# Remaking the head of the expert stage: squares by halves, router on two column tiles, rows of experts 0 and 1 made on PE, norm weight applied at the transposes

## The chip, the cores and the metric

The kernel runs on one core of one Trainium2 chip. The metric is the device time of one execution in microseconds (us). Engines: PE (TensorE), DVE (VectorE), ACT (ScalarE), POOL (GpSimd), SP (SyncE, which here only issues DMAs).

## What is computed

Two layers over 512 tokens of width 1024, fp32. Layer 0 mixes with RWKV-7 and causal pooling, layer 1 with differential attention. Both end with the same mixture of experts, which this change is about:

```python
hn = _rmsnorm(x, norm_ffn[layer], RMS_EPS)
x = x + _hier_moe(hn, ...)
# _hier_moe: top-1 of 4 groups, then top-2 of its 8 experts (32 experts in all)
p_grp = jax.nn.softmax(xf @ w_group + b_group, axis=-1)
g_idx = jnp.argmax(p_grp, axis=-1)
e_logits = (xf @ w_expert + b_expert).reshape(-1, 4, 8)
top_v, top_i = lax.top_k(e_in, 2)
wts = jax.nn.softmax(top_v, axis=-1) * g_w
# each expert: (silu(x @ w_gate[e]) * (x @ w_up[e])) @ w_down[e], D 1024, hidden 512
```

The final output is RMS-normed once more.

## The kernel before

Tokens lie on partitions: `x_sb` is [128, 4 tiles, 1024]. The norm before the experts is n = 1 (layer 0) and n = 3 (layer 1). The order on every engine is the order of its code; engines meet at semaphores.

**Head of the expert stage.** DVE adds the output projection to `x_sb` in eight pieces, first half of the columns first (L1505). PE turns the raw rows chunk by chunk (`norm_transposes`, L719): 8 chunks of 4 transposes, into banks 0 to 3, and DVE (even chunks, L1302) and ACT (odd, L1872) copy them out times the norm weight, into `hnT`. Then PE runs the router, 8 matmuls of 36 by 512 (L986). ACT squares whole rows with a running sum (L1852) after its copies, POOL makes the inverse root `rstd` (L2211, L2212). DVE normalises the rows into `hn` (L1284: x times rstd times the weight row `g_row`), ahead of its router work. ACT copies the logits (L1876), PE turns them back (L990), and DVE runs some forty small operations (L1539 to L1610): group, two experts, one-hot choices in `hot16` (L1567), which PE sums into ranks (L997 to L1000), and from these the slots (`slot_ix`, L1589). An expert has 64 slots (TB) in the DRAM tensor `expert_rows`; what does not fit goes to extra blocks.

**Dispatch.** POOL scatters the normed rows by eight indirect DMAs of 128 rows (L2275), 4.2 MB. ACT waits for all eight, then loads two experts' rows at a time (`load_rows`, L2068, 0.5 MB).

**Expert loop.** Per expert: PE turns the 64 rows (`block_transposes`, L1006 a matmul, L1008 seven transposes), ACT copies them (`block_copy`, L2032), PE runs gate and up side by side on two column tiles (L1015, L1016), ACT takes a tanh (L2029), DVE makes the hidden values (L1613, L1616), PE turns them (L1021, L1023), ACT copies (L2035), PE runs down (L1029), ACT and DVE split the result into two parts (L2038, L1619), PE spreads it over tokens (L1037) and DVE adds it (L1628). In PE's order: gate and up of e, half of combine e-2, turn of e+1, down of e-1, hidden turn of e, rest of combine.

**Weights.** One expert has 6.3 MB: gate, up and down of 2 MB, each loaded in two halves by SP (L606) into two sets of buffers. The loads of experts 0 and 1 are issued before the stage. Those of expert e wait for e-2: the first halves of gate and up until PE is through half of its gate and up (`s_uph`), the second halves until it is through all (`s_up`), those of down for `s_dnh` and `s_down`:

```python
sp.wait_ge((s_up if k < 2 else s_down) if second else (s_uph if k < 2 else s_dnh), EXPERTS * l + e - 1)
```

Loads on one queue go in order, so a waiting load holds those behind it.

## Time and profile before

| | us |
|---|---|
| median of 3 runs | 1803.88 (1798.02 to 1806.32) |
| profiled execution, its own time | 1792.8 |
| span of that execution | 1791.2 |
| layer 0: last residual add ends, first gate matmul of expert 0 | 362.51, 410.09 |
| layer 1: the same | 1216.55, 1263.4 |
| mean granted clock of PE | 0.948 |
| DMA, mean over the span | 271 GB/s |
| slots ready to first dispatch, layers 0 and 1 | 0.98, 0.34 |
| block turned to next gate matmuls, in the loop | 5.5 |

A line of the busy view gives, for a stretch, each engine's busy time, the granted PE clock (1.00 is 2.4 GHz, 0.50 is 1.2) and the load of the DMA engines. The chain of waits follows the work that ended last back to what released it; a DMA in it means that everything behind it waited for that transfer. A group's mean is over its instructions, and where neighbours overlap their starts lie closer than the mean.

### The profile page before, as it was taken

The page shows a single profiled execution, that of the slowest core. Times are in us where ns is not written, and L with a number is a line of the kernel's source. Part 1 is how long each engine was busy: PE and PEld are TensorE (multiplying, and loading weights), DVE is VectorE, ACT ScalarE, POOL GpSimd, SP SyncE. Part 2 cuts the span into 40 slices and gives each one's busy share as a digit, 9 for nine tenths or more (in the row PEclk, how much of TensorE's full clock was granted, in tenths as well). Part 3 has the DMA queues.
Part 4 walks back from the last instruction along what each step waited for, and adds up shares of the span by engine and source line. Part 5 has one row for each costly group of instructions (what it writes and reads, how often), then busy time and mean ns, then how long its engine had stood idle before and what let it go on. Part 6 is the DMA issues. An engine that isn't in the chain of part 4 may idle for free.

```text
span 1791.2 us, 28375 instructions
## 1 busy us (share of the span) xinstructions
PE 1602.3 (89%) x10904; PEld 908.9 (51%) x10904; DVE 895.5 (50%) x1238; ACT 404.1 (23%) x837; POOL 166.2 (9%) x184
## 2 busy tenths in 40 slices
PE   6997879948999999999979998895899999999995
PEld 5675866723444444444457775572344444444442
DVE  3365353452555555554644446635155555545564
ACT  4642112221111111111132235531111111111111
POOL 3463221320000000000010001102000000000000
PEclk9999999978999999999979998897899999999997
DMA  8711000547999999999921230016799999999993
GB/s 261 278 48 60 4 3 18 231 163 304 420 421 422 421 421 421 422 421 421 413 71 49 94 141 1 1 48 255 302 420 422 421 422 422 422 422 421 421 379 151
DMA packets 94744, 486.23 MB, mean 271 GB/s; under 512 B 19757, under 2 KB 21293, under 8 KB 43630
## 3 DMA queue, kind: packets, MB, share of 16 engines
q1 hardware_dynamic: 82222, 452.07, 62.1%
q10 hardware_dynamic: 9632, 18.16, 2.7%
q0 software_dynamic: 2816, 14.94, 2.1%
q8 instruction: 55, 0.90, 0.2%
q14 instruction: 19, 0.16, 0.0%
HBM read 462.34 MB, written 22.81 MB: 271 GB/s over the span
## 4 chain that ended last, share of the span: by engine, by line
PE 62%; DMA 20%; DVE 9%; ACT 2%; issue 2%; POOL 2%; SPq 2%; DVEq 0%; POOLq 0%; ACTq 0%; PEldq 0%
PE bank_pair L1015 18%; DMA second_slot<-in_moe_w_up 18%; PE bank_pair L751 15%; PE bank_pair L1029 8%; PE bank_pair L1037 5%; PE bank_pair L733 3%; PE bank_pair L1008 2%; PE bank_pair L1021 1%; SPq L673 1%; PE bank_pair L1228 1%; DVE stat L1757 1%; DMA scratch<-expert_rows 1%; POOL expert_rows L2275 1%; PE bank_pair L1248 1%; PE bank_pair L1006 1%
## 5 line engine op out<-in xcount | busy, mean ns | idle before, releaser
L1628 DVE SCALAR_TENSOR_TENSOR x_sb<-bank_pair,scratch,x_sb 128x1024 f32<-128x1024 f32 x260 | 321.9, 1279 | 17.7 <-PE bank_pair L1037 15.0
L1015 PE MATMUL bank_pair<-shared_scratch,scratch 128*64 128x512 f32 x528 | 241.9, 608 | 2.3 <-ACT scratch L2032 2.3
L1015 PE MATMUL bank_pair<-first_slot,scratch 128*64 128x512 f32 x512 | 229.6, 597 | 15.1 <-DMA second_slot<-in_moe_w_up 15.1
L1016 PE MATMUL bank_pair<-shared_scratch,scratch 128*64 128x512 f32 x528 | 241.9, 608 | 0.0
L1016 PE MATMUL bank_pair<-second_slot,scratch 128*64 128x512 f32 x512 | 229.6, 597 | 0.0
L1613 DVE SCALAR_TENSOR_TENSOR small_scratch<-small_scratch,bank_pair 64x512 f32<-64x512 f32 x65 | 44.2, 681 | 358.4 <-ACT small_scratch L2029 358.4
L1037 PE MATMUL bank_pair<-scratch_r 64*128 64x512 f32 x1040 | 192.4, 426 | 8.4 <-DVE x_sb L1628 6.8
L1037 PEld LDWEIGHTS bank_pair<-scratch_r 64*128 64x128 f32 x1040 | 116.2, 191 | 78.3 <-issue 51.8
L2029 ACT ACTIVATE small_scratch<-bank_pair 64x512 f32<-64x512 f32 x65 | 38.5, 592 | 518.3 <-PE bank_pair L1016 518.3
L1015 PEld LDWEIGHTS bank_pair<-shared_scratch,scratch 128*64 128x64 f32 x528 | 69.8, 139 | 152.8 <-issue 140.7
L1015 PEld LDWEIGHTS bank_pair<-first_slot,scratch 128*64 128x64 f32 x512 | 66.2, 137 | 158.7 <-issue 129.8
L1029 PE MATMUL bank_pair<-shared_scratch,small_scratch 128*64 128x512 f32 x528 | 120.6, 599 | 0.5 <-ACT small_scratch L2035 0.5
L1029 PE MATMUL bank_pair<-third_slot,small_scratch 128*64 128x512 f32 x512 | 116.9, 599 | 0.0
L1619 DVE TENSOR_TENSOR scratch_r<-bank_pair,scratch_r 128x512 fp32r<-128x512 f32 x65 | 44.9, 691 | 124.8 <-ACT scratch_r L2038 124.8
L751 PE MATMUL bank_pair<-scratch_r,second_slot_r 128*128 128x512 f32 x288 | 92.4, 398 | 3.3 <-DVE scratch L1337 3.0
L751 PE MATMUL bank_pair<-scratch_r,third_slot_r 128*128 128x512 f32 x256 | 88.2, 416 | 0.8 <-PE bank_pair L751 0.6
L2038 ACT ACTIVATE scratch_r<-bank_pair 128x512 fp32r<-128x512 f32 x65 | 38.8, 597 | 202.5 <-PE bank_pair L1029 202.5
L751 PE MATMUL bank_pair<-third_slot_r,scratch_r 128*128 128x512 f32 x256 | 81.1, 398 | 0.9 <-PE bank_pair L751 0.9
L2223 POOL TENSOR_TENSOR second_slot_r<-first_slot,second_slot_r 128x512 fp32r<-128x512 f32 x48 | 65.5, 1372 | 105.8 <-ACT second_slot_r L1840 105.2
L1016 PEld LDWEIGHTS bank_pair<-shared_scratch,scratch 128*64 128x64 f32 x528 | 69.9, 140 | 0.0
L1016 PEld LDWEIGHTS bank_pair<-second_slot,scratch 128*64 128x64 f32 x512 | 66.2, 137 | 0.0
L1008 PEld LDWEIGHTS bank_pair<-cst,scratch 64*128 64x128 f32 x455 | 65.9, 223 | 0.0
(320 smaller groups left out, 2361.2 us busy)
## 6 DMA issues: line engine op xcount, KB each, us to landing
shared_scratch<-in_moe_w_gate SPq DMA_DIRECT2D x64, 1024.0 KB, 20.0
shared_scratch<-in_moe_w_up SPq DMA_DIRECT2D x64, 1024.0 KB, 22.1
shared_scratch<-in_moe_w_down SPq DMA_DIRECT2D x64, 1024.0 KB, 23.7
third_slot<-in_moe_w_down SPq DMA_DIRECT2D x64, 1024.0 KB, 22.1
first_slot<-in_moe_w_gate SPq DMA_DIRECT2D x64, 1024.0 KB, 20.2
second_slot<-in_moe_w_up SPq DMA_DIRECT2D x64, 1024.0 KB, 22.8
scratch<-expert_rows ACTq DMA_DIRECT2D x32, 512.0 KB, 7.9
first_slot<-in_a_w_in SPq DMA_DIRECT2D x16, 512.0 KB, 10.2
```

The source lines that it names most:

```text
L733: ins = pe.matmul(out_of(h, s), l_of(h, s), r_of(h, s), start=True, stop=True)
L751: ins = pe.matmul(o_, l_, r_, start=(first and k == 0), stop=(last and k == 2))
L1008: ins = pe.transpose(XTB[:, TB * c:TB * c + TB], cut[:, c, :], eye)
L1015: pe.matmul(o_[0:TB, :], xT[par][:, c, :], gate_w[:, c, :], start=(c == 0), stop=(c == NC - 1))
L1016: ins = pe.matmul(o_[TB:2 * TB, :], xT[par][:, c, :], up_w[:, c, :], start=(c == 0), stop=(c == NC - 1))
L1029: ins = pe.matmul(YB[TB * half:TB * half + TB, :], hT[par][:, c, :], w[:, c, 512 * half:512 * half + 512], start=(c == 0), stop=(c == 3))
L1037: ins = pe.matmul(bank_pair[2 + i % 2][:, half, :], chosen[par][r, P * i:P * i + P], (eR, eL)[rest][par][r, :], start=(rest == 0), stop=(r ...
L1613: return dve.scalar_tensor_tensor(out=h1[par], in0=th[par], scalar=1.0, in1=GU[0:TB, :], op0=ALU.add, op1=ALU.mult)
L1619: return dve.tensor_tensor(eL[par], YB, eR[par], ALU.subtract)
L1628: return dve.scalar_tensor_tensor(out=x_sb[:, i, :], in0=bank_pair[2 + i % 2].rearrange("p a b -> p (a b)"), scalar=expert_wts[:, i, bass. ...
L2038: return act.activation(eR[par], YB, ACT.Copy)
L2223: pool.tensor_tensor(aL[g % 4][:, 0:w], a_weights(g), aR[g % 4][:, 0:w], ALU.subtract).then_inc(s_clp, 1)
```

## The change

- Squares are taken in halves of 512 columns, ahead of ACT's copies, each as soon as its piece of the residual is added; `ss` has 8 columns and POOL adds the two halves.
- The router's 8 chunks go on two column tiles: even chunks to partitions 0 to 35 of bank 4, odd ones to 64 to 99. Its first pair comes after six turned chunks. ACT and DVE copy a part each into `lgT`, zeroed before, and a matmul with the table `two_of_36` sums both and turns them back.
- The normed rows are made by ACT without the norm weight (L1284 and `g_row` go). The weight is applied when ACT copies a turned block out: `block_copy` is 8 instructions of 64 columns.
- The rows of experts 0 and 1 don't come from the dispatch. DVE builds `first_rows` from rank and choice: a column for each slot of the two experts, rstd in the row of its token. 32 matmuls of 128x128x128 multiply `x_sb` by it, which gathers, scales and turns in one. ACT copies them out (`first_copies`).
- The spread of the slots over partitions (`slots_spread`) and the wait for all slots move behind gate and up of expert 0. ACT waits for the dispatch and loads the rows of experts 2 and 3 after the tanh of expert 0.
- The turn of a block or of hidden values begins with a nop and a transpose in place of the matmul. Some semaphores are shared to make room.

```diff
-                for c in range(NC):
-                    ins = pe.matmul(bank(4)[0:36, :], w_router[:, c, :], hnT[:, c, :], start=(c == 0), stop=(c == NC - 1))
...
+                def routed(c0):
...
+                    for k in range(2):
+                        ins = pe.matmul(bank(4)[64 * k:64 * k + 36, :], w_router[:, c0 + k, :], hnT[:, c0 + k, :], start=(c0 == 0), stop=(c0 == NC - 2))
+                    return ins
+
+                for c in range(6):
+                    turned(c)
+                pe.wait_ge(s_rw, 64 * (l + 1))
+                routed(0)
+                turned(6)
+                turned(7)
+                routed(2)
+                routed(4)
+                routed(6).then_inc(s_lg, 1)
+                pe.wait_ge(s_lgc, 2 * l + 2)
                 for i in range(NT):
-                    ins = pe.transpose(bank(5)[:, 256 + 36 * i:256 + 36 * i + 36], lgT[:, P * i:P * i + P], ident[0:36, 0:36])
+                    o_ = bank(5)[:, 256 + 36 * i:256 + 36 * i + 36]
+                    ins = pe.matmul(o_, lgT[:, P * i:P * i + P], K("two_of_36"), start=True, stop=True)
...
+                pe.wait_ge(s_dpc, l + 1)
+                for c in range(NC):
+                    for i in range(NT):
+                        ins = pe.matmul(first_bank(c)[:, P * (c % 2):P * (c % 2) + P], cut[:, i, c, :], first_rows[:, i, :], start=(i == 0), stop=(i == NT - 1))
+                    ins.then_inc(s_dp, 1)
+                pe.nop().then_inc(s_xt, 2)
...
-                pe.matmul(XTB[:, 0:TB], cut[:, 0, :], eye, start=True, stop=True)
-                for c in range(1, NC):
+                pe.nop().then_inc(s_turn, 1)
+                for c in range(NC):
...
-                    for i in range(NT):
-                        dve.scalar_tensor_tensor(out=hn[:, i, :], in0=x_sb[:, i, :], scalar=cols["rstd"][:, i:i + 1], in1=g_row, op0=ALU.mult, op1=ALU.mult).then_inc(s_hn, 1)
...
+                own.next(dve.scalar_tensor_tensor(out=key, in0=bank(4)[:, 0:128].rearrange("p (i e) -> p i e", i=NT)[:, :, 0:2], scalar=1.0, in1=hot16[:, :, 0:2], op0=ALU.add, op1=ALU.mult))
+                two = first_rows.rearrange("p i (k s) -> p i k s", k=2)
+                own.next(dve.tensor_tensor(two, K("one_to_64").unsqueeze(1).unsqueeze(1).to_broadcast([P, NT, 2, TB]), key.unsqueeze(3).to_broadcast([P, NT, 2, TB]), ALU.is_equal))
+                dve.tensor_tensor(first_rows, first_rows, over(cols["rstd"], P), ALU.mult).then_inc(s_dpc, 1)
...
+                def half_squares():
+
+                    for half in range(2):
+                        for i in range(NT):
+                            act.wait_ge(s_res, 8 * (n // 2) + NT * half + i + 1)
...
+                    for i in range(NT):
+                        act.activation(hn[:, i, :], x_sb[:, i, :], ACT.Copy, scale=cols["rstd"][:, i:i + 1]).then_inc(s_hn, 1)
...
-            def block_copy(par):
-                return act.activation(xT[par], XTB.rearrange("p (c t) -> p c t", c=NC), ACT.Copy)
+            def block_copy(l, par):
+                for c in range(NC):
+                    ins = act.activation(xT[par][:, c, :], XTB[:, TB * c:TB * c + TB], ACT.Copy, scale=cols[f"g_ffn{l}"][:, c:c + 1])
+                return ins
...
+                def first_step():
+
+                    tanh(0, 0)
+                    act.wait_ge(s_disp, 16 * 2 * NT * (l + 1))
+                    load_rows(2)
+                    hround(0, 0)
...
+                    if n in (1, 3):
+                        own.next(pool.tensor_tensor(cols["ss"][:, 0:4], cols["ss"][:, 0:4], cols["ss"][:, 4:8], ALU.add))
```

PE, between the ranks and the gate matmuls of expert 0 (bank_pair is PSUM, cst the constants). Before:

```order
L1000 MATMUL bank_pair<-choices,count_tables 128x32 x4
L1106 MATMUL bank_pair<-scratch,cst 128x512 [waits slot_diagonals]
L1106 MATMUL bank_pair<-scratch,cst 128x512
L1006 MATMUL bank_pair<-cst,scratch 128x64 [waits rows_loaded,slots_made]
L1008 MATMUL bank_pair<-cst,scratch 128x64 x7
L1015 MATMUL bank_pair<-shared_scratch,scratch 64x512 [waits block_copied,slot_full4,slot_full3]
```

Now:

```order
L1033 MATMUL bank_pair<-choices,count_tables 128x32 x4
L1039 MATMUL bank_pair<-scratch,x_sb 128x128 [waits first_choices]
L1039 MATMUL bank_pair<-scratch,x_sb 128x128 x31
L1055 MATMUL bank_pair<-shared_scratch,scratch 64x512 [waits block_copied,slot_full4,slot_full3]
L1056 MATMUL bank_pair<-shared_scratch,scratch 64x512
```

The slot spread and the turn of loaded rows no longer stand ahead of the gate matmuls; 32 matmuls that wait for DVE's `first_choices` do.

PE, now, behind the gate and up matmuls of expert 0:

```order
L1056 MATMUL bank_pair<-shared_scratch,scratch 64x512
L1151 MATMUL bank_pair<-scratch,cst 128x512 [waits block_copied,slot_diagonals]
L1151 MATMUL bank_pair<-scratch,cst 128x512
L1063 MATMUL bank_pair<-cst,scratch 128x64 [waits slots_made,hidden_made]
L1063 MATMUL bank_pair<-cst,scratch 128x64 x3
L1055 MATMUL bank_pair<-first_slot,scratch 64x512 [waits block_copied,hidden_made,slot_full1,slot_full0]
```

The spread stands where the turn of expert 1's rows stood.

ACT, from the norm to the tanh of expert 0. Before:

```order
L1872 ACTIVATE scratch<-bank_pair,vec 128x512 [waits norm_transposed] x4
L1852 ACTIVATE scratch,vec<-x_sb 128x1024 [waits residual_added] x4
L1876 ACTIVATE scratch<-bank_pair 36x512 [waits square_sums,logits_mm]
L2044 ACT_TABLE_LOAD
L2044 ACTIVATE scratch<-scratch 128x16 [waits router_vector]
L2047 ACTIVATE scratch<-scratch 128x4 [waits router_vector]
L2068 DMA scratch<-expert_rows 128x1024 [waits rows_dispatched]
L2080 ACTIVATE scratch<-bank_pair 128x1024 [waits slots_spread_mm]
L2032 ACTIVATE scratch<-bank_pair 128x512 [waits block_transposed]
L2029 ACTIVATE small_scratch<-bank_pair 64x512 [waits gate_up_mm]
```

Now:

```order
L1896 ACTIVATE scratch,vec<-x_sb 128x512 [waits residual_added] x8
L1927 ACTIVATE scratch<-bank_pair,vec 128x512 [waits norm_transposed] x4
L1929 ACTIVATE scratch<-bank_pair 36x512 [waits logits_mm]
L1933 ACTIVATE scratch<-x_sb,vec 128x1024 [waits square_sums,rstd_made]
L1933 ACTIVATE scratch<-x_sb,vec 128x1024 x3
L2103 ACT_TABLE_LOAD
L2103 ACTIVATE scratch<-scratch 128x16 [waits router_vector]
L2106 ACTIVATE scratch<-scratch 128x4 [waits router_vector]
L2141 ACTIVATE scratch<-bank_pair,vec 128x64 [waits first_rows_mm] x16
L2086 ACTIVATE small_scratch<-bank_pair 64x512 [waits gate_up_mm]
L2127 DMA scratch<-expert_rows 128x1024 [waits rows_dispatched]
L2094 ACTIVATE small_scratch<-bank_pair 128x256 [waits hidden_transposed]
```

The wait for the dispatch now stands behind the tanh of expert 0 and ahead of the copy of its hidden values.

## Rows read from the trace of the kernel before

**Rows 1.** Busy time by stretch: us, PE, PEld, DVE, ACT, POOL, granted clock, DMA share, GB/s.

```profile
440.00:500.00 60.00, 60.00 (x320) 27.27 (x318) 32.63 (x36) 8.69 (x16) 0.00 (x0) 1.00 1.01 421
700.00:800.00 100.00, 96.22 (x505) 42.78 (x505) 53.27 (x59) 14.01 (x26) 0.00 (x0) 1.00 1.01 421
```

**Rows 2.** The chain that ended last, inside layer 0's expert loop: start, us, what.

```profile
459.40 3.58 PE bank_pair L1029 x16
474.11 3.58 PE bank_pair L1029 x16
...
663.91 26.79 DMA second_slot<-in_moe_w_up
695.00 26.81 DMA second_slot<-in_moe_w_up
```

**Rows 3.** SyncE's queue: first load of expert 2, layer 0, then layer 1.

```profile
415.64 0.33 SPq L606 DMA_DIRECT2D shared_scratch<-in_moe_w_gate  x1
...
1268.94 0.33 SPq L606 DMA_DIRECT2D shared_scratch<-in_moe_w_gate  x1
```

**Rows 4.** The chain, heads of the expert stages: layer 0; the last row is layer 1.

```profile
359.77 2.74 DVE x_sb L1505 x4
...
366.77 4.16 ACT scratch L1852 x8
...
377.34 0.67 DVE scratch L1539 x4
...
384.66 0.12 PE bank_pair L1000 x4
...
389.15 0.18 DVE slot_ix L1589
...
399.68 4.77 DMA expert_rows<-scratch,slot_ix
...
410.09 1.08 PE bank_pair L1015
...
420.46 9.00 DMA scratch<-expert_rows
...
1213.81 2.74 DVE x_sb L1505 x4
```

**Rows 5.** PE in order of time; an fp32 matmul is two records, a transpose is one.

```profile
366.87 7.03 PE L986 MATMUL bank_pair<-scratch 128*36 128x512 f32 x16 [0.82 <-DVE scratch L1302]
...
1117.36 0.83 PE L1248 MATMUL bank_pair<-scratch,shared_scratch 128*128 128x128 f32 x6
1118.06 0.66 PE L1255 MATMUL bank_pair<-cst,scratch 128*128 128x128 f32 x4
```

**Rows 6.** The chain: the same attention matmul (L1248) elsewhere; the extra expert's block copy.

```profile
1142.56 1.28 PE bank_pair L1248 x6
...
1754.48 0.61 ACT scratch L2032
```

**Rows 7.** Busy time by stretch around the start of expert 0, columns as group 1.

```profile
410.00:415.00 5.00, 4.91 (x14) 1.72 (x16) 0.00 (x0) 0.00 (x0) 0.00 (x0) 0.61 0.00 0
415.00:420.00 5.00, 5.00 (x27) 2.27 (x24) 0.19 (x1) 0.59 (x1) 0.00 (x0) 1.00 0.65 226
```

**Rows 8.** DMA queues at 397 to 399, then 424 to 426: packets, MB, share of engines.

```profile
q0 software_dynamic: 203, 0.77, 97.2%
...
q1 hardware_dynamic: 80, 0.52, 62.3%
q10 hardware_dynamic: 79, 0.32, 39.3%
```

**Rows 9.** Groups by form: shapes, count | busy us, mean ns of one | idle before.

```profile
L2166 ACT ACTIVATE shared_scratch<-bank_pair 128x128 f32<-128x128 f32 x8 | 2.2, 273 | 0.0
L2158 ACT ACTIVATE shared_scratch<-bank_pair,stat 128x128 f32<-128x128 f32 x16 | 6.0, 405 | 0.0
L1738 DVE TENSOR_TENSOR scratch<-shared_scratch 128x512 f32<-128x512 f32 x16 | 11.1, 694 | 0.6
```

145 lines of the change are left out of this document (84 added, 61 removed).

## The prediction

> **What bounds the kernel now.** I read the busy time by stretch first. Inside the expert loop the DMA engines are full at 421 GB/s, both where PE is busy all the time and where it is not [rows 1]. The chain of waits tells how the two relate. Early in the loop it runs over PE: the down matmuls of one expert and the next are 14.71 us apart (474.11 less 459.40). From about 650 us it runs over the weight loads, 31.09 us for two experts, so 15.55 us each [rows 2]. PE is thus 0.84 us per expert faster than the weights. It starts ahead, with two experts loaded early, and lives on that lead until it is used up. Each expert stage therefore ends when its stream of weights ends, and since the stream never pauses, that is when it starts plus its bytes at 421 GB/s. It starts when expert 0 has used the first half of its gate and up weights, which frees the space for expert 2 [rows 3]. So what I price is one interval in each layer: from the last residual add to the first load of expert 2.
>
> In layer 0 the last add ends at 359.77 + 2.74 = 362.51 us, and the load is issued at 415.64: **53.1 us**. In layer 1 it is 1268.94 - 1216.55 = **52.4 us** [rows 3, 4]. The chain over it: transposes and evacuation, squares on ACT (to 370.93), normed rows on DVE, which hold back the router until 377.34, its vector work until the ranks end at 384.78, slots at 389.33, dispatch landed at 404.45, rows read back, transposed and copied, gate and up matmuls from 410.09 [rows 4]. During the long pause PE's clock falls to the 1.2 GHz level.
>
> **The change, as times after the last add (t).** *Router.* PE now turns six chunks first. 29 transposes took 3.54 us here (362.51 to 366.05, the start of L986 less its wait), 0.122 each [rows 5], so the 21 that remain after the add end at t = 2.6. The 16 records of router matmuls took 7.03 us [rows 5], 0.44 each; on two column tiles two run at once, as gate and up do, so 8 pairs are 3.5 us. With the last two chunks' transposes (1.0) PE is done at t = 7.1, where before it was 11.4. Copies by ACT and DVE side by side, 0.75 with the handover (such a copy is 0.61 [rows 6]), and the spreading matmuls, now 8 fp32 records at 0.12 where 4 transposes stood, 1.0: t = 8.9. The squares are hidden: the first half's run under the output projection, of the second half's only the last tile's 0.6 us follows the add, and the sum on POOL adds 0.3 to a chain that ends near t = 2.5. If this cover were gone, nothing would wait before t = 8.9. The normed rows leave DVE; ACT does them from t = 7.8 to 12.1, and the dispatch needs them only at t = 22. Zeroing the logit tile fits in DVE's wait for the first transposes.
>
> *First two experts.* From L1539 to the end of the ranks is 384.78 - 377.34 = 7.44 us [rows 4]: t = 16.4. Then three new DVE operations before the slots: a small one at 0.2, two of 128x512 at 0.694 [rows 9], with gaps 1.65: t = 18.0. Then 32 matmuls of 128 columns, 64 records. The like of them, attention's value matmuls, start 0.117 us apart at full clock ((1118.06 - 1117.36)/6) [rows 5] and 1.28/6 = 0.213 apart at the lower level [rows 6], so 64 records cost **7.5 to 13.6 us**. Before, after a like pause, the gate matmuls began at 410.09 [rows 4], with a short run of transposes ahead of them, and the clock rose at about 413.9 (mean 0.61 over 410 to 415 [rows 7]), 3.8 us into them. I take 4.8 us at the low level (22 records) and 42 at full, 9.8 us: t = 27.9. ACT follows with small copies of 64 columns. Their nearest rows are 273 ns without and 405 ns with a per-partition operand at 128 columns [rows 9]; neighbours overlap by some 0.1, so I take 0.27 between starts, range 0.2 to 0.35. Two come after the last matmul: gate and up start at t = 28.6. Four chunks at full clock, 3.5 us: load of expert 2 issued at **t = 32.1**. All of them run at the 2.4 GHz level now, where the first ones ran at 1.2 before [rows 7]. The interval shrinks by 53.1 - 32.1 = 21.0 us in layer 0 and 52.4 - 32.1 = 20.3 in layer 1.
>
> *What is given back: dispatch and stream now overlap.* Slots come at t = 18.0 + 4.5 = 22.5; the dispatch takes about 15.1 us from slots to landing (389.33 to 404.45 [rows 4]), alone until t = 37.6 in layer 0 and some 0.7 earlier in layer 1, where POOL answered sooner. It alone fills 97% of the engines with 0.77 MB in 2 us [rows 8]. The stream flows from t = 33.6 (issue to first bytes about 1.5: the share is 0.65 over 415 to 420 [rows 7]). So 3.3 us (2.6 in layer 1) of dispatch, about 1.2 and 1.0 MB, must pass with the stream: 3.0 and 2.3 us. **Net: 18.0 us in each layer.**
>
> *Why the rows of experts 2 and 3 should not stop it.* ACT waits for the dispatch before it loads them; behind that wait stand the copy of expert 0's turned hidden values and the slot spread. Against the weights a small queue gets 39% of the engines [rows 8], so the last 1.2 MB take 7 us: landed near t = 41. The read then takes up to 9.0 us under load [rows 4]: t = 50. PE wants it at t = 46 (28.6, twice 7.1 for gate and up, 3.2 for the slot spread and expert 0's hidden values) and idles 4 us; expert 2's first half ends at 50 + 9 = 59. The stream has work until 33.6 + 12.2 MB at 421 GB/s = t = 62.6. A margin of 3.6 us, so free.
>
> *Steady loop.* The block copy becomes eight small ones, 1.6 to 2.8 us for 0.6. It is hidden under the down matmuls (3.58 us [rows 2]) that run between transposes and the next gate matmuls. The leading fp32 matmul of each turn becomes a transpose and a nop; I take 0.2 to 0.4 us less PE per expert, worth nothing under the stream, but 0.7 us per layer in the last two experts. At the end of layer 1 the extra expert's block copy is on the chain [rows 6]: +1.3.
>
> The DMA queue rule of the Trainium skill (DMA: Bandwidth & Descriptors, Queues, rings and completion order) says that an engine takes turns between the queues that have work, a packet at a time. Here the ACT queue got 39.3% beside SyncE's 62.3% [rows 8]: roughly turns. By an equal share the last of the dispatch would land about 1.5 us sooner; the sum stays. The same skill (ScalarE: Activation LUTs, What ACT_TABLE_LOAD costs) gives an ACTIVATE with one pointer operand 279 ns plus 0.833 per column, less 93 where neighbours overlap, an estimate of 0.24 us between our copies; the sum would be 0.1 us better.
>
> **Sum.** 18.0 + 18.0 + 1.4 - 1.3 = **36 us**. The profiled execution took 1792.8 us (span 1791.2), so it would take 1757. The timed runs have their median at 1803.9, 11 us above it; the same 36 us give **1768 us**.
>
> **Rivals.** (1) *The rows of experts 2 and 3 come late and the stream starves.* If the dispatch gets half the share seen, its rest takes 14 us, the read ends at t = 57 and expert 4's load is issued 3.5 us after the stream ran dry: 4 to 6 us per layer, 1776 to 1780. For it: two queues and the weights overlap here for the first time, and one of them writes. Against: the 39%. (2) *PE stays at the lower level* over the first rows and half of expert 0's gate: 13.6 for 9.8 and 3.4 more, 7 per layer, 1782. For it: small matmuls with a wait after them. Against: the rise at 413.9 after no more work than this. (3) *More than forecast*: the clock rises at once and dispatch is nearly over, 1753 to 1760. (4) *Slower*: the eight block copies. They have about 5.5 us from the turn to the next gate matmuls, and the stream leaves 0.84 us more; beyond that each expert grows. To eat 36 us and 9 more over 62 experts, eight must take 7.1 us, 0.88 each. At 128x64 they'd exceed even the 0.405 row at twice the size [rows 9], so this is unlikely; it would give 1813 or more. (5) *The gain doesn't reach the end*: the stages are bound by something after the stream, PE for one, which would leave 1795 to 1804. The 26.8 us DMA pieces in the chain speak against it.
>
> **Chances.** Forecast (1760 to 1776) 68%, rival 1 12%, rival 2 7%, rival 3 7%, rival 4 2%, rival 5 4%. Leaving out the last two and parts of the others gives 1753 to 1783. A measurement of this kernel tells about 0.5% (9 us) from no change: faster 0.94, same 0.03, slower 0.03.
>
> **What would show it.** Each step: logits on DVE near t = 9, the 64 records starting at t = 18 and taking about 10 us, clock rising within them; expert 2's load at t = 32; the dispatch landing near t = 41; DMA share 1.0 without a gap from t = 34 to the end of the stage; both expert stages 18 us shorter. It would be wrong if the stream showed a gap, or if the loop's two-expert period left 31.09 us.

## The result and the profile after

| | before | changed |
|---|---|---|
| median of the timed runs | 1802.56 us (1798.02 to 1806.32, 4 runs) | 1774.68 us (1768.20 to 1777.04, 4 runs) |
| ratio, 95% interval | | 0.984 (0.981 to 0.988) |
| profiled execution (span) | 1792.8 (1791.2) | 1775.28 (1773.3) |

The kernel before has one run more here than in the table ahead of the prediction. The change takes 27.9 us off the medians, where 36 were forecast. The median lies in the range forecast (1760 to 1776), but only 1.3 us from its upper end, and the interval of the ratio (22 to 35 us off) leaves the 36 out. The two profiled executions differ by only 17.5 us, and that has to be cleared up first. The chain of waits of the changed kernel, where its last residual add of layer 0 ends:

```profile
369.45 2.74 DVE x_sb L1545 x4
```

It ends at 372.2 us, where it was 362.5 before [rows 4]: 9.7 us later, in a stage that the change barely touches. The busy time by stretch of both kernels there (stretch, its length, busy time of PE, PEld, DVE, ACT, POOL, then granted clock, DMA share, GB/s), first before, then after:

```profile
150.00:200.00 50.00, 38.80 (x1013) 35.28 (x1014) 27.38 (x40) 10.87 (x19) 13.96 (x12) 0.90 0.07 24
200.00:250.00 50.00, 37.95 (x1393) 35.97 (x1390) 24.77 (x41) 7.14 (x13) 9.30 (x8) 0.93 0.01 4
```

```profile
150.00:200.00 50.00, 39.49 (x838) 32.10 (x839) 24.81 (x37) 11.59 (x20) 13.51 (x11) 0.82 0.07 23
200.00:250.00 50.00, 39.13 (x1292) 37.26 (x1289) 23.08 (x38) 7.24 (x13) 8.99 (x8) 0.80 0.01 4
```

The granted clock is 0.82 and 0.80 for 0.90 and 0.93. In later executions of kernels with this same mixer the add ends anywhere from 362 to 374 us, again with the clock (below), so this is the execution, and not the change. From here on I compare pieces that are counted from the last residual add of a layer.

The timeline of PE in layer 0's head (start, duration, engine, line, operation, out and operands, shapes, count, idle before):

```profile
371.60 3.23 PE L1000 MATMUL bank_pair<-cst,x_sb 128*128 128x128 f32 x24
374.76 1.05 PE L1008 MATMUL bank_pair<-scratch 128*36 128x512 f32 x4
375.75 1.15 PE L1000 MATMUL bank_pair<-cst,x_sb 128*128 128x128 f32 x8
376.83 2.77 PE L1008 MATMUL bank_pair<-scratch 128*36 128x512 f32 x12
380.40 1.08 PE L1023 MATMUL bank_pair<-cst,scratch 128*128 128x36 f32 x8 [0.80 <-DVE scratch L1343]
390.84 15.55 PE L1039 MATMUL bank_pair<-scratch,x_sb 128*128 128x128 f32 x64 [1.71 <-DVE scratch L1619]
```

Router and choices came nearly as forecast: VectorE's logits (L1582) start at 381.62, t = 9.4 after the last add, and the first choices are ready at 390.80, t = 18.6. Then the 64 records of the first rows take **15.55 us**, 0.243 each, where 9.8 were forecast and 13.6 was the upper bound. The busy time by stretch says that the clock is not the reason:

```profile
390.80:395.00 4.20, 4.16 (x17) 4.16 (x18) 3.79 (x14) 0.00 (x0) 0.00 (x0) 0.50 0.00 0
395.00:400.00 5.00, 5.00 (x23) 5.00 (x22) 4.33 (x15) 1.04 (x4) 3.16 (x3) 0.87 0.31 126
400.00:405.00 5.00, 5.00 (x22) 5.00 (x23) 0.60 (x3) 0.52 (x2) 3.78 (x5) 1.00 0.95 371
```

17 records in 4.2 us at clock 0.50 and 22 in 5 us at clock 1.00 are about the same pace (the starts lie 0.240 and 0.238 us apart), and PEld, the engine's weight loads, is busy without a pause in both. What follows took about the time forecast. ScalarE's small copies (L2141), the gate matmuls, and the first loads of expert 2 in both layers:

```profile
406.43 2.16 ACT L2141 ACTIVATE scratch<-bank_pair,vec 128x64 f32<-128x64 f32 x10 [3.29 <-PE bank_pair L1039]
407.09 0.61 PE L1055 MATMUL bank_pair<-shared_scratch,scratch 128*64 128x512 f32 x1 [0.70 <-ACT scratch L2141]
410.78 0.33 SPq L617 DMA_DIRECT2D shared_scratch<-in_moe_w_gate  x1
1247.95 0.33 SPq L617 DMA_DIRECT2D shared_scratch<-in_moe_w_gate  x1
```

The load comes at t = 38.6 in both layers (the last add of layer 1 ends at 1209.33), for 53.1 and 52.4 before [rows 3, 4]. From the last residual add to the end of the 32 experts, layer 0 takes 524.1 us for 538.9, and layer 1 521.6 for 535.4 (1730.94, where its extra expert begins, for 1751.96 before). The stages are 14.8 and 13.8 us shorter, and the heads 14.5 and 13.8: what the head gains reaches the end whole.

The extra expert of layer 1 gives some back. From its block's turn on, the chain of waits of the changed kernel:

```profile
1730.94 1.22 PE bank_pair L1077 x4
1732.16 1.01 PE bank_pair L1048 x8
1733.26 0.15 issue
1733.41 1.55 ACT scratch L2090 x7
1734.96 0.12 issue
1735.08 1.11 PE bank_pair L1055
...
1748.53 5.09 PE bank_pair L1069 x16
```

From the last combine to the gate matmuls it is 4.14 us for 3.25, which is the eight block copies (1.55 for 0.61 [rows 6]). Gate and up take 10.14 us for 8.87 and the down matmuls 5.09 for 3.68: PE was at the low level for longer here, 2.7 us in all. These down matmuls take 3.65 us in before and in two of the later traces and 5.1 to 6.6 in the others. The kernel before has one trace only, so whether the change has a part in this stays open.

### The profile page after: what moved, and what is told of

It is laid out like the page before. It is cut to its first block, busy times and chain, and to the rows that moved or that the text cites. A ratio compares the mean times of both kernels' runs of the same rounds, so it can differ in the third digit from the quotient of the medians.

```text
span 1773.3 us, 28826 instructions
## 1 busy us (share of the span) xinstructions
PE 1595.6 (90%) x10878; PEld 899.0 (51%) x10878; DVE 885.3 (50%) x1240; ACT 486.5 (27%) x1316; POOL 167.7 (9%) x186
## 4 chain that ended last, share of the span: by engine, by line
PE 52%; DMA 33%; DVE 7%; issue 2%; SPq 2%; ACT 2%; POOL 1%; DVEq 0%; POOLq 0%; ACTq 0%; PEldq 0%
DMA second_slot<-in_moe_w_up 33%; PE bank_pair L755 16%; PE bank_pair L1055 13%; PE bank_pair L1069 4%; PE bank_pair L737 4%; PE bank_pair L1077 3%; PE bank_pair L1039 2%; SPq L684 1%; PE bank_pair L1272 1%; PE bank_pair L1048 1%; DVE stat L1804 1%; PE bank_pair L1261 1%; DVE x_sb L1675 1%; PE bank_pair L1292 1%; POOL scratch L2317 1%
## 5 line engine op out<-in xcount | busy, mean ns | idle before, releaser
L1055 PE MATMUL bank_pair<-first_slot,scratch 128*64 128x512 f32 x512 | 231.3, 597 | 36.1 <-DMA second_slot<-in_moe_w_up 36.1
L1055 PE MATMUL bank_pair<-shared_scratch,scratch 128*64 128x512 f32 x528 | 240.9, 603 | 13.8 <-DMA shared_scratch<-in_moe_w_up 10.5
L1077 PE MATMUL bank_pair<-scratch_r 64*128 64x512 f32 x1040 | 188.7, 424 | 8.7 <-DVE x_sb L1675 6.9
L2090 ACT ACTIVATE scratch<-bank_pair,vec 128x64 f32<-128x64 f32 x488 | 106.8, 330 | 91.1 <-PE bank_pair L1048 91.1
```

What stands on the lines that cost most here:

```text
L1055: pe.matmul(o_[0:TB, :], xT[par][:, c, :], gate_w[:, c, :], start=(c == 0), stop=(c == NC - 1))
L1077: ins = pe.matmul(bank_pair[2 + i % 2][:, half, :], chosen[par][r, P * i:P * i + P], (eR, eL)[rest][par][r, :], start=(rest == 0), stop=(r ...
L2090: ins = act.activation(xT[par][:, c, :], XTB[:, TB * c:TB * c + TB], ACT.Copy, scale=cols[f"g_ffn{l}"][:, c:c + 1])
```

## The experiments

All kernels are compared by pieces of their profiled execution. *Start* is the end of layer 0's last residual add. *Load* is the time from a layer's last residual add to its first load of expert 2. *Experts* is the time from the same point to the end of the last add of the expert stage, the extra expert of layer 1 included. The medians come from several rounds of runs, so small differences are better read from the ratios, each taken against the kernel before in its own round.

| kernel | median, us | ratio (95%) | start | load L0, L1 | experts L0 | experts L1 |
|---|---|---|---|---|---|---|
| before | 1802.6 | 1 | 362.5 | 53.1, 52.4 | 538.9 | 562.0 |
| changed | 1774.7 | 0.984 (0.981 to 0.988) | 372.2 | 38.6, 38.6 | 524.1 | 551.5 |
| e0_changed | 1773.7 | 0.985 (0.982 to 0.988) | 371.8 | 38.6, 38.6 | 524.1 | 549.9 |
| e1_adjacent | 1772.0 | 0.983 (0.980 to 0.987) | 373.4 | 33.2, 32.8 | 523.3 | 553.7 |
| e2_adjacent_busy | 1773.4 | 0.985 (0.982 to 0.988) | 362.0 | 31.9, 31.9 | 526.2 | 551.2 |
| e6_twice | 1807.5 | 1.004 (1.002 to 1.005) | 367.1 | 55.6, 53.9 | 541.5 | 567.7 |
| e4_gathered_busy | 1778.0 | 0.986 (0.983 to 0.990) | 373.6 | 32.3, 31.9 | 524.1 | 553.7 |
| e9_gathered_busy_order | 1775.8 | 0.986 (0.983 to 0.988) | 368.3 | 32.2, 31.9 | 522.9 | 552.4 |
| e5_by_dispatch | 1792.5 | 0.996 (0.995 to 0.998) | 368.9 | 49.3, 48.1 | 534.8 | 559.3 |
| e7_one_copy | 1771.2 | 0.983 (0.981 to 0.986) | 365.8 | 38.6, 38.6 | 524.3 | 552.6 |
| e12_slots_first | 1766.0 | 0.982 (0.979 to 0.984) | 365.2 | 35.1, 36.8 | 521.1 | 550.2 |
| e13_half_dispatch | 1734.2 | (see there) | 370.0 | 32.3, 31.9 | 517.8 | |
| e14_changed_half_dispatch | 1748.2 | (see there) | 369.2 | 38.6, 40.3 | 523.8 | |
| e15_slots_first_idle | 1767.0 | 0.981 (0.978 to 0.983) | 367.0 | 36.5, 37.0 | 522.3 | 548.1 |

Layer 0's experts are the clean column; layer 1's contains the extra expert, whose matmuls run at either clock level, and moves by 2 to 3 us from that alone. Up to the last add of the 32nd expert, layer 1 takes 538.0 us in before, 524.2 in the changed kernel, 525.7 in e1, 526.1 in e2, 525.8 in e4, 523.8 in e9, 522.3 in e12 and 523.0 in e15.

**The changed kernel once more.** No edit.

> The changed kernel again, beside the others of this call, for their traces to stand on one chip. The time up to layer 0's last residual add was 372.2 us in the trace of after and 362.5 in that of before, though the change doesn't reach there but for three merged semaphores. Theory A (the granted clock differs from run to run): here too it goes with the granted clock of 150 to 250 us, and another execution of the same kernel comes out anywhere from 360 to 373. Theory B (the merged semaphores cost 9.7 us): 372 again, whatever the clock. Ratio to before 0.984 either way.

It started at 371.8, which alone would fit both theories. But e2_adjacent_busy, which has the merged semaphores too, starts at 362.0. Its stretches are those of the kernel before:

```profile
150.00:200.00 50.00, 38.89 (x1030) 35.52 (x1030) 27.07 (x40) 10.45 (x18) 13.99 (x12) 0.90 0.07 24
200.00:250.00 50.00, 37.90 (x1385) 35.79 (x1381) 25.11 (x42) 7.14 (x13) 8.87 (x7) 0.93 0.02 4
```

Theory B falls by this. Theory A holds: over all fourteen traces the start goes with the mean granted clock from 50 to 350 us. It is 0.95 and 0.94 in before and e2_adjacent_busy (362.5 and 362.0), 0.93 in e7_one_copy and e12_slots_first (366 and 365), 0.91 to 0.92 in six others (367 to 370), and 0.90 in both executions of the changed kernel, e1_adjacent and e4_gathered_busy (372 to 374).

**Is it the spacing of the stationary operand?**

```diff
-                        ins = pe.matmul(first_bank(c)[:, P * (c % 2):P * (c % 2) + P], cut[:, i, c, :], first_rows[:, i, :], start=(i == 0), stop=(i == NT - 1))
+                        ins = pe.matmul(first_bank(c)[:, P * (c % 2):P * (c % 2) + P], x_sb[:, i, P * c:P * c + P], first_rows[:, i, :], start=(i == 0), stop=(i == NT - 1))
```

> The matmuls that make the rows of experts 0 and 1 take 128 neighbouring columns of x_sb as their stationary operand in place of every eighth one. It changes which columns come out, so the values of experts 0 and 1 are wrong; the count, size and type of all instructions stay. In the changed kernel the 64 records take 15.56 us, 0.243 each, and at the same pace before and after the clock goes from 0.50 to 1.00. Theory 'spaced load' (reading the stationary operand with a step of 8 elements sets the pace): the records fall to 0.213 each at the low level and 0.117 at the high one, 64 records to about 9.6 us, the first load of expert 2 comes 6 us earlier after the last residual add (32.6 for 38.6), and the whole is 12 us below the changed kernel, about 1763. Theory 'form' (a 128 x 128 record of this kind costs 0.243 wherever its operand stands): still 15.6 and no change in time.

The first rows in layer 1:

```profile
1225.86 9.68 PE L1039 MATMUL bank_pair<-scratch,x_sb 128*128 128x128 f32 x64 [1.71 <-DVE scratch L1619]
```

In layer 0 they take 10.15. Nothing but the step of the operand changed, so the step of 8 elements is the cause of 15.55, and the form by itself costs what the prediction took (9.8). At the low level the starts lie 0.213 us apart for 0.240 with the step, at the high level 0.112 for 0.238: the step costs little at the low level and more than doubles the time at the high one.

The trace of before held a warning. Its turn of a block begins with an fp32 matmul (L1006) and goes on with transposes (L1008) of the same rows, both with a step of 8 in the stationary operand. The groups of the engine's weight loads there (count, then busy us and mean ns of one):

```profile
L1008 PEld LDWEIGHTS bank_pair<-cst,scratch 64*128 64x128 f32 x455 | 65.9, 223 | 0.0
L1006 PEld LDWEIGHTS bank_pair<-cst,scratch 64*128 64x128 f32 x130 | 36.0, 317 | 35.2 <-issue 31.5 <-DMA scratch<-expert_rows 1.1
```

In the loop, at clock 1.00, the two loads of that matmul start 0.23 us apart (457.95 and 458.18), those of the transposes 0.11.

But the 12 us didn't come: layer 0's load is 5.4 us earlier and its experts end only 0.8 us earlier. PE in layer 0, waiting for the rows of expert 2, and SyncE's loads around it:

```profile
426.54 1.11 PE L1048 MATMUL bank_pair<-cst,scratch 64*128 64x64 f32 x8 [6.66 <-DMA scratch<-expert_rows]
```

```profile
406.56 0.33 SPq L617 DMA_DIRECT2D shared_scratch<-in_moe_w_gate  x1
...
420.29 0.43 SPq L617 DMA_DIRECT2D second_slot<-in_moe_w_up  x1
431.30 2.45 SPq L617 DMA_DIRECT2D shared_scratch<-in_moe_w_down  x2
```

PE idles 6.7 us, and the next load waits until 431.30, for expert 0's down matmuls, which stand behind that turn. This is rival 1 of the prediction, with the load only 5.4 us earlier than in the changed kernel: the last packet of the dispatch, at t = 37.8 there, comes at 44.3 beside the stream, and the rows of expert 2 are in at 53.2. After its idle time PE also stands at clock 0.50, from t = 52 to 59.

**The same, with PE kept at work.**

```diff
+                for _ in range(6):
+                    pe.matmul(bank(0), ident, cst[:, 0:T], start=True, stop=True)
                 pe.wait_ge(s_oh, l + 1)
...
+                for _ in range(2):
+                    pe.matmul(bank(0), ident, cst[:, 0:T], start=True, stop=True)
                 pe.wait_ge(s_dpc, l + 1)
```

> As e1_adjacent (values of experts 0 and 1 wrong), and TensorE is kept at work with matmuls whose result nobody reads: six of 128x512 while VectorE makes the choices and two between the ranks and the first choices. If the spacing is the cause in e1, what is left of the low clock in the first rows goes too: all 64 records at 0.117, 7.5 us, 2 us per layer less than e1_adjacent, 4 us in all. If the clock can't be held in this way the first rows stay as in e1. If six are too many the ranks start late, by up to 3 us.

The 64 records took 7.68 and 7.31 us. The clock was not held all the time: it fell at t = 17 and was back at the high level by t = 20.6 and 20.1, as the records began. They started 1.2 to 1.5 us late, since the last two matmuls ran at the low level and ended after the first choices were ready. The load is at 31.9, and the experts end 2.1 us *later* than in the changed kernel: PE's wait for the rows grew to 10.45 us, and its clock was at 0.50 from t = 48 to 62.

**Is it one for one at all?**

```diff
-                    for i in range(NT):
+                    for i in [*range(NT), *range(NT)]:
                         ins = pe.matmul(first_bank(c)[:, P * (c % 2):P * (c % 2) + P], cut[:, i, c, :], first_rows[:, i, :], start=(i == 0), stop=(i == NT - 1))
```

> The matmuls of the first rows are issued twice over (same result). Theory 'one for one' (each us before the first load of expert 2 is a us at the end, as the weight stream runs without a pause): 15.56 us more in each layer, 31 more in all, about 1806, as slow as the kernel before. Rival 'cover' (the loop's engines have slack that takes some of it up, or the dispatch is what ends last): less than 25 more.

The records take 30.8 us, 15.2 more, and the gate after them begins at a lower clock (0.66 over t = 50 to 55), so the load is 17.0 us later. The experts of layer 0 end 17.4 us later, and the whole is 33 us above the changed kernel. In this direction it is one for one. So the changed kernel stands at a bend: a later load costs its full delay, an earlier one returns next to nothing.

**The adjacent operand with nothing else changed in what is computed.** ScalarE gathers the columns while it is idle.

```diff
+        gathered = [S2[:, at_:at_ + D].rearrange("p (c q) -> p c q", c=NC) for at_ in (0, 2 * D, 2 * UNIT, 2 * UNIT + D)]
...
+                for i in range(NT):
+                    ins = act.activation(gathered[i], x_sb[:, i, :].rearrange("p (q c) -> p c q", c=NC), ACT.Copy)
+                ins.then_inc(s_dpc, 1)
```

> A right-valued form of e2_adjacent_busy: ScalarE, idle from 384.4 to 395 us in layer 0, copies x_sb in four instructions (some 1.06 us each by its row-normalizing copies) into free memory with the columns of each stationary operand side by side, and the first rows are made from that copy; TensorE is kept at work as in e2. Theory: the copies end by t=17 after the last residual add, ahead of the first choices at 18.6, so the first rows take 7.5 us as in e2 and the first load of expert 2 comes at t=32. From e1 and e2 the rest is known too: with that load at 32 the rows of expert 2 come late (TensorE waited 10.5 us for them in e2) and the weight stream pauses, so the time is that of the changed kernel, 1770 to 1775, and not 13 us below it. Rival: the copies end after the choices, and the first rows start up to 3 us later, 1776 to 1780.

```profile
381.57 4.25 ACT L1938 ACTIVATE scratch<-x_sb,vec 128x1024 f32<-128x1024 f32 x4
385.73 7.90 ACT L2107 ACTIVATE scratch<-x_sb 128x1024 f32<-128x1024 f32 x4
```

The gathering copies, which read with a step of 8, take 1.97 us each where plain ones of that size take 1.06. They end at t = 20.0, after the first choices at 18.6, and PE waits for them. The load is at 32.3 all the same, the experts of layer 0 end where they did in the changed kernel (those of layer 1 are 1.6 us later up to the 32nd), and the median of 1778 us lies at the rival's end of the two ranges.

**Is the pause of the stream made by the order?**

```diff
-                    elif not last:
+                    elif not last and behind == 2:
                         transposed(e + 1, 1 - par, n + 1 if par == 1 else n)
                     if behind >= 1:
                         down(e - 1, 1 - par, n if par == 1 else n - 1)
+                    if behind == 1:
+                        transposed(e + 1, 1 - par, n + 1)
...
+                    hround(0, 0)
+                    act.wait_ge(s_sb, l + 1)
+                    act.activation(slot_row, bank67.rearrange("p a b -> p (a b)"), ACT.Copy).then_inc(s_sfb, 1)
                     act.wait_ge(s_disp, 16 * 2 * NT * (l + 1))
                     load_rows(2)
-                    hround(0, 0)
-                    act.wait_ge(s_sb, l + 1)
-                    act.activation(slot_row, bank67.rearrange("p a b -> p (a b)"), ACT.Copy).then_inc(s_sfb, 1)
```

> e4_gathered_busy with another order in two places: TensorE does the down projection of expert 0 ahead of the block turn of expert 2, and ScalarE copies the turned hidden block and the slot row ahead of its wait for the dispatch. Theory 'queued behind the rows': in e1 and e2 the pause of the weight stream is no matter of bandwidth: the loads of expert 2's down weights and of all behind them wait for expert 0's down projection, which stands behind the block turn of expert 2 on TensorE, which waits for the rows. With the order changed the stream runs on, and the 6.6 us per layer that the first load gains are kept to the end: 1760 to 1763. Rival 'late rows': the gate and up of expert 2 are as late as before, so its slots come free as late and the stream pauses one load further on: 1768 to 1775.

The pause ahead of the down weights of expert 2 is gone (they are issued at 415.56, right behind), yet the experts of layer 0 end only 1.1 us earlier, and the median doesn't move. The busy time by stretch shows where the 6.4 us of the earlier load go. Changed kernel, then this one, each in stretches of 5 us from t = 25 on:

```profile
397.18:402.18 5.00, 5.00 (x23) 5.00 (x22) 2.95 (x13) 0.52 (x2) 3.79 (x5) 1.00 0.73 289
402.18:407.18 5.00, 4.30 (x20) 4.14 (x21) 0.00 (x0) 1.27 (x6) 3.43 (x4) 1.00 0.96 374
407.18:412.18 5.00, 5.00 (x24) 2.00 (x26) 0.00 (x0) 1.41 (x7) 0.00 (x0) 1.00 0.64 203
412.18:417.18 5.00, 4.67 (x20) 1.91 (x18) 1.37 (x2) 0.65 (x2) 0.00 (x0) 1.00 0.92 374
```

```profile
393.32:398.32 5.00, 4.30 (x33) 3.33 (x34) 2.94 (x13) 2.67 (x12) 3.79 (x5) 1.00 0.74 292
398.32:403.32 5.00, 5.00 (x26) 1.90 (x22) 0.00 (x0) 0.00 (x0) 3.40 (x4) 1.00 0.93 315
403.32:408.32 5.00, 4.67 (x20) 1.86 (x18) 1.54 (x3) 1.89 (x3) 0.00 (x0) 1.00 0.98 364
408.32:413.32 5.00, 5.00 (x26) 1.69 (x24) 1.07 (x2) 0.00 (x0) 0.00 (x0) 1.00 1.02 428
```

In the changed kernel the transfers are busy with the dispatch until t = 37.8 and have one hole (0.64) before the stream. An earlier load can only fill that hole; beyond it, stream and dispatch share the same engines, and at less than 421 GB/s (315 and 364). Later the stream has a hole of its own. PE waits for the rows of expert 2, and the load for expert 4, which waits for PE, comes later than in the changed kernel. First the changed kernel, then this one:

```profile
433.10 0.35 SPq L617 DMA_DIRECT2D shared_scratch<-in_moe_w_gate  x1
432.18:437.18 5.00, 5.00 (x28) 1.91 (x25) 0.16 (x1) 0.59 (x1) 0.00 (x0) 1.00 1.01 419
```

```profile
423.74 0.78 PE L1053 MATMUL bank_pair<-cst,scratch 64*128 64x64 f32 x5 [6.51 <-DMA scratch<-expert_rows]
432.24 0.35 SPq L618 DMA_DIRECT2D shared_scratch<-in_moe_w_gate  x1
428.32:433.32 5.00, 5.00 (x22) 1.75 (x20) 0.71 (x1) 0.00 (x0) 0.00 (x0) 0.83 0.96 377
433.32:438.32 5.00, 5.00 (x34) 2.54 (x31) 2.10 (x3) 1.42 (x6) 0.00 (x0) 1.00 0.94 365
```

The load for expert 4 is at t = 63.9 for 60.9, though that for expert 2 was 6.4 us earlier, and from t = 60 to 70 the rate is down to 377 and 365 GB/s. So the rival 'late rows' holds, and the median of 1775.8 lies just above its range. The same account for the kernels so far, layer 0, t counted from the last residual add:

| kernel | load, expert 2 | MB, t = 20 to 50 | MB, t = 50 to 75 | load, expert 4 | experts end |
|---|---|---|---|---|---|
| changed | 38.6 | 8.32 | 10.47 | 60.9 | 524.1 |
| e1_adjacent | 33.2 | 9.03 | 9.96 | 64.4 | 523.3 |
| e2_adjacent_busy | 31.9 | 9.14 | 8.71 | 67.2 | 526.2 |
| e4_gathered_busy | 32.3 | 9.19 | 9.48 | 65.2 | 524.1 |
| e9_gathered_busy_order | 32.2 | 9.11 | 10.12 | 63.9 | 522.9 |

An early load gains 0.7 to 0.9 MB before t = 50, which is 1.7 to 2.1 us at 421 GB/s, and loses 0.35 to 1.8 MB (0.8 to 4.2 us) afterwards. The new order brought that loss from 2.4 us in e4 to 0.8. From t = 20 to 120 the changed kernel moves 37.75 MB and this one 38.20; the 0.45 MB more are 1.1 us, just what was gained. This sum is bookkeeping and no cause of its own: it comes out, within some 0.5 us, wherever the stream runs without a hole behind t = 75. How much of the later loss is the wait for the rows and how much the clock of 0.50 behind it (t = 51 to 62) was not separated.

**How much is the router's side, how much the first rows?** The hunks of the first rows are taken back: `transposed(0, ...)` waits for rows read from DRAM after the dispatch.

```diff
-                pe.wait_ge(s_dpc, l + 1)
-                for c in range(NC):
...
+                slots_spread()
+                transposed(0, 0, 0)
                 step(0, 0, 0, behind=0)
...
+                act.wait_ge(s_disp, 16 * 2 * NT * (l + 1))
+                load_rows(0)
```

> The changed kernel with the rows of experts 0 and 1 fetched from DRAM after the dispatch as before: no matmuls for them, no choices for them on VectorE; squares by halves, the router on two column tiles, the norm weight at the transposes and the order inside the loop stay. The slot numbers were ready at t=26.8 before, 22.9 in the changed kernel, of which 1.3 are the operations left out here, so 21.5. Theory 'sum of two parts': the first load of expert 2 at t=53.1-5.3=47.8, 5.3 us per layer from the router's side and 9.2 from the first rows, about 1790. Rival: the dispatch's own time grows when it starts earlier or the norm rows come late, and the router's part brings nothing, 1798 to 1802.

Slots are ready at t = 21.5 as expected; the load is at 49.3, 1.5 later than expected. 1.15 us of that are the eight block copies, on the chain here:

```profile
410.00 1.75 ACT L2079 ACTIVATE scratch<-bank_pair,vec 128x64 f32<-128x64 f32 x8 [3.08 <-PE bank_pair L1042]
```

where one took 0.60 before. So the router's side brings 3.9 us of layer 0's 14.5 and the first rows 10.7. Both reach the end (experts 4.0 us and 10.7 us shorter), and the median lies 8 us under that of the kernel before in the same round (1800.1).

**What do the eight block copies cost?**

```diff
-                for c in range(NC):
-                    ins = act.activation(xT[par][:, c, :], XTB[:, TB * c:TB * c + TB], ACT.Copy, scale=cols[f"g_ffn{l}"][:, c:c + 1])
-                return ins
+                return act.activation(xT[par], XTB.rearrange("p (c t) -> p c t", c=NC), ACT.Copy)
```

> The changed kernel with one block copy for each expert in place of eight, which leaves the norm weight out of every expert but 0 and 1 (in a test with weights of one it would not show). Theory 'hidden in the loop': only the copy of the one extra expert is on the chain, 1.55 against 0.61 us, 1 us less in layer 1 and up to 1 in layer 0, 1772 to 1774. Rival 'the copies hold the loop up': more than 4 us less, under 1770.

Layer 0's experts end at the same time (524.3 for 524.1), so in the loop the copies are free. The median is 3 us under the changed kernel, which its interval can't tell from 1 us or from 5; the trace favours the first theory.

**Slots first.** With the first rows at 7.5 us there is room to compute the slots ahead of the first choices, so that the dispatch starts 1.5 us earlier:

```diff
                 own.next(dve.tensor_copy(slot_ix.rearrange("p k i -> p (k i)"), sf))
                 dve.nop().then_inc(s_slot, 2)
+                own.next(dve.scalar_tensor_tensor(out=key, in0=bank(4)[:, 0:128].rearrange("p (i e) -> p i e", i=NT)[:, :, 0:2], scalar=1.0, in1=hot16[:, :, 0:2], op0=ALU.add, op1=ALU.mult))
...
+                dve.tensor_tensor(first_rows, first_rows, over(cols["rstd"], P), ALU.mult).then_inc(s_dpc, 1)
```

> e9_gathered_busy_order with the slot numbers computed ahead of the choices for the first rows on VectorE (three operations, 1.5 us, moved behind them), and four matmuls in place of two that keep TensorE at work in the longer gap. Theory 'bytes from the dispatch on': in e9 the transfers are busy from the start of the dispatch without a hole (shares 0.93 and more from t=30 after the last residual add), 38.20 MB moved by t=120 against 37.75 in the changed kernel, and the 0.45 MB at 421 GB/s are the 1.1 us that layer 0's experts ended earlier; only an earlier dispatch helps from there. It now starts 1.5 us earlier, so the experts of layer 0 end 521.4 us after the last residual add (522.9 in e9, 524.1 in the changed kernel), 3 us less than e9 in all, though the first load of expert 2 comes later than there, at t=35 to 36 for 32.2. Rival 'first load': the end goes with the first load of expert 2, so it is 3 us later per layer than in e9.

The load came *later* than in e9 (35.1) and the experts of layer 0 ended *earlier*, at 521.1 (521.4 expected). From t = 20 to 120 it moves 39.20 MB, 1.0 more than e9, which is 2.4 us; 1.9 were gained. The theory covers about two thirds of it: the first packet of the dispatch comes 1.8 us earlier, and 0.68 MB (1.6 us) are gained before t = 50. The other 0.36 MB (0.9 us) come from t = 50 to 75, because PE doesn't wait for the rows of expert 2 any more and the load for expert 4 is back at 60.4. The rival (the end goes with the first load) is refuted, in layer 1 too: with the load at 36.8 for 31.9 in e9, the 32nd expert ends 1.5 us earlier. Its median of 1766.0 us (1763.4 to 1769.9) is the lowest of the kernels that leave nothing out, 8 us under the changed kernel (4 to 6 by the ratios). The intervals of the two ratios overlap; the piece of layer 0, which came out within 0.2 us in the three executions that share the changed kernel's head (524.1, 524.1, 524.3), is 3.0 us shorter.

**Half a dispatch**, in e9's kernel and in the changed one:

```diff
-                for k in range(2):
+                for k in range(1):
                     for i in range(NT):
                         pool.indirect_dma_start(out=xp, out_offset=bass.IndirectOffsetOnAxis(ap=slot_ix[:, k, i:i + 1], axis=0),
```

> e9_gathered_busy_order with the rows dispatched for the first choice of each token only (rows of second choices are left out): 2.1 MB written in place of 4.2 in each layer. Theory 'bytes from the dispatch on': 2.1 MB at 421 GB/s are 5.0 us, layer 0's experts end at 518.0 for 522.9, 10 us less in all, about 1765. Rival 'something else in the loop takes the gain' (the block turn of expert 2, the order of the queues): under 2 us per layer.

> The changed kernel itself with the rows dispatched for the first choice only (rows of second choices are left out). Its stream starts at t=38.6, when the dispatch is nearly over (transfers busy 0.64 from t=35 to 40). Theory 'bytes from the dispatch on': the dispatch costs here what of it runs beside the stream, at most from 38.6 to the 42 at which the wait for it ended: 0 to 1.5 us per layer less, experts of layer 0 end at 522.6 to 524.1. Rival: the dispatch costs 5 us per layer here too.

Layer 0's experts end at 517.8 (518.0 expected) in the first, and at 523.8 (522.6 to 524.1 expected) in the second. The same 2.1 MB cost 5.2 us where the load comes early and 0.3 us where it comes at 38.6. In the changed kernel the whole dispatch has landed by t = 37.8, before the stream starts, so nothing waits for it; in e9 it lands at 46.6. That is the bend again, from the other side. Half a dispatch also lands earlier and takes away PE's wait for the rows, so e13 doesn't tell bytes from waiting. The totals, 1734 and 1748 us, were not expected. Without the rows of second choices layer 0's output is another, layer 1 makes other choices, and it has no extra expert any more (some 27 us in before, 30 in the changed kernel), so only layer 0 may be compared with the other kernels.

**Without the matmuls that keep PE at work**, in e12's kernel:

> e12_slots_first without the matmuls that only keep TensorE at work. Theory: after 6 us and more without work TensorE starts the first rows at the low level, so they take 9.7 us as in layer 1 of e1_adjacent and not 7.4, and the first load of expert 2 comes at t=37.4 for 35.1. The dispatch is over by then (it ran from t=22.5), so the transfers stand still for about 2 us more: the experts of layer 0 end 1 to 2.3 us later than in e12 (521.05), at 522.1 to 523.4, and the whole is 1768 to 1771. Rival 'bytes alone': the end goes with the start of the dispatch and nothing changes, 1766.

The first rows take 8.79 us (9.7 expected), the load is at 36.5, and layer 0's experts end at 522.3. The theory holds in layer 0 (1.2 us), but the median, 1767.0, lies below the 1768 to 1771 expected and can't be told from 1766.0: in layer 1 of e12 the first rows took 8.94 us in spite of the extra matmuls. Keeping PE at work is worth about a microsecond in layer 0.

## Why the prediction was right, and what it mis-sized

- **What bounds the kernel** was right for the changed kernel, and it carries the result: an expert stage ends with its weight stream, and the stream starts with the first load of expert 2. There 14.5 and 13.8 us in the head gave 14.8 and 13.8 at the end, and e6_twice gave 17.4 for 17.0. That the stream never pauses was wrong for a load near t = 32, the place where the prediction had put it: e1, e2, e4 and e9 all run down between t = 50 and 75.
- **Router, squares, norm rows:** logits at 9.4 (8.9 forecast), first choices at 18.6 (18.0). The squares were hidden as forecast.
- **The first rows** are the step that failed: "64 records cost 7.5 to 13.6 us", 9.8 taken, 15.55 measured in each layer. The bounds came from matmuls whose stationary operand lies in one piece. The 64 records read every eighth column, and e1_adjacent shows that this alone is worth 5.4 to 5.9 us. The transposes of the same x_sb with the same step ran 0.122 apart [rows 5], which seemed to clear it; the fp32 matmul at L1006, 0.23 between its two weight loads, was the row that would have told. Transposes, one record each, don't pay for the step; fp32 matmuls, with two, do. Why is open. I hadn't asked what in the new matmuls was unlike the row that I took.
- **Copies and gate:** 0.7 us from the last record to the gate matmuls as forecast, copies 0.216 apart (0.27 taken). The estimate from the Trainium skill (ScalarE: Activation LUTs, What ACT_TABLE_LOAD costs), 0.24, was the nearer one. The gate ran at the high level throughout, as forecast.
- **Load of expert 2:** 32.1 forecast, 38.6 measured: 5.8 us of the first rows and 0.6 before them.
- **What is given back** (3.0 and 2.3 us) was mis-sized too, and this was covered up: with the load at 38.6 nothing is given back. With the load near where I had put it, e1_adjacent gives back 4.4 us in layer 0 (53.1 - 33.2 = 19.9 in the head, 15.5 at the end) and 7.4 in layer 1, and e4_gathered_busy 6.0 and 8.4. I had the dispatch's rest at 39% beside the stream, landed at t = 41, and PE idle for 4 us without harm. It landed at 44 to 47, PE idled 6.7 us in e1 and 10.5 in e2, the stream ran down, and mixed transfers ran below 421 GB/s. So even with 9.8 us for the first rows the gain would have been some 15.5 and 12.3 us, not 18.0 in each layer. Rival 1, which lets the rest of the dispatch take 14 us, names this mechanism: from the first bytes of the stream it took some 10 to 14. In the changed kernel itself it doesn't occur.
- **Loop:** the period of PE fell from 14.71 to 14.16 us per expert (0.2 to 0.4 less forecast), worth nothing under the stream, as said. The last two experts brought 0.2 us in layer 0 and nothing in layer 1, not 0.7 in each. The block copy of the extra expert cost 0.9 (1.3 forecast); the 2.7 us from the lower clock in that expert were not in the sum.
- **Rival 2** (the clock stays low through the first rows and into the gate) had nearly the right duration for the rows, from a cause that the trace refutes: the pace is 0.24 at both levels.
- **The sum:** 36 forecast, 27.9 measured. The pieces give 14.8 + 13.8 - 0.9 = 27.7 without the clock in the extra expert and 25.0 with it; the interval of the medians holds both. From the forecast one comes there by 36.1 - 6.5 - 6.5 for the heads, + 3.0 + 2.3 for what was not given back, - 1.1 for the last experts and + 0.4 for the block copy. That the number fell into the range is in part luck: part of what the first rows cost too much (11.6 us in both layers) was made good by the 5.3 us that were not given back. Starting from the median rather than from the profiled execution was right: the trace of before reached its last residual add at 362.5, where all but one of the thirteen others needed 365 to 374.

## What to carry to other kernels

Before pricing a matmul by a row of the trace, compare the layout of both operands as well as shape and type: a step in the stationary operand of an fp32 matmul doubled its cost at the high clock level and added little at the low one, and the same step in a transpose cost nothing. When a wait is shortened ahead of a stream of transfers, add up what the transfer engines do from the first byte on, not from the stream's first load: here the gain ended where the stream met the dispatch. Behind that point an earlier dispatch or fewer bytes helped, and so did a stream that didn't run down later, even with a later first load. Follow the wait that was shortened one step further as well: the rows that PE needed next came late, and with them the next load. A prediction can also land in its range by two errors of opposite effect, so each step should be read for itself.

## What the runs showed of the hardware

- The 128x128 fp32 matmul with a stationary operand of every eighth element: starts 0.240 and 0.238 us apart at granted clocks 0.50 and 1.00 (0.243 with the end of the last); with neighbouring elements 0.213 and 0.112, and 64 records took 7.3 us at the high level. The Trainium skill (SBUF — State Buffer, Door 1: The DMA port swizzle) says that reads that stay in one 16-byte line run at full rate and each step to a new line pays. A step of 32 bytes leaves the line each time; the matmuls at the high level and ScalarE's gather agree with that, the transposes of the same operand (0.122 apart) don't.
- ScalarE: 1.97 us for a 128x1024 copy that reads with a step of 8, 1.06 us without.
- Dispatch and weight stream together moved 315 and 364 GB/s at DMA shares of 0.93 and 0.98 in e9, the dispatch alone 374 at 0.96 in the changed kernel, the stream alone 421 at 1.0. Beside the stream the last packet of the dispatch came at t = 44 to 47, alone at 37.8.
- The same mixer, up to layer 0's last residual add, takes 362 to 374 us in fourteen executions, with mean granted clocks of 0.95 down to 0.90 between 50 and 350 us.
